# Four slots of raw weights and three of split parts, in place of three and four

## The diff under test

One slot of the split parts goes and one raw slot comes. The two constants also set how far ScalarE rounds ahead, which loads stand in front of the tables at the start, and which unit lies in which slot. Nothing else is changed.

```diff
 UNIT = 8
-RAW, SPLIT = 3, 4
+RAW, SPLIT = 4, 3
 UNIT_HALVES = (slice(0, 4 * 128), slice(4 * 128, 8 * 128))
```

## The computation

```python
def swiglu(h, w_gate, w_up, w_down):
    return (jax.nn.silu(h @ w_gate) * (h @ w_up)) @ w_down

def first_block(x, ...):
    for layer in range(DEPTH):
        ...
        m = mixer_block(h, positions, w_in[layer], ...)
        x = x + rms_norm(m, norm_mix_post[layer]).astype(x.dtype)
        h = rms_norm(x, norm_ffn_pre[layer])
        f = swiglu(h, w_ffn_gate[layer], w_ffn_up[layer], w_ffn_down[layer])
        x = x + rms_norm(f, norm_ffn_post[layer]).astype(x.dtype)
    return x
```

## Where the time went without the edit

| | before |
|---|---|
| median time, us | 2651.29 |
| the profiled execution, its own time, us | 2653.75 |
| its span, us | 2651.8 |
| TensorE busy, us (share) | 2606.7 (98%) |
| GpSimd busy, us (share) | 1663.5 (63%) |
| ScalarE busy, us (share) | 1340.4 (51%) |
| VectorE busy, us (share) | 1486.6 (56%) |
| mean granted TensorE clock | 0.998 |
| share of the 16 DMA engines taken by the data queue | 45.7% |

### One profiled run, no edit

One profiled execution on the slowest core, in us unless ns is written; L12 is line 12 of the kernel. 1 busy time (PEld: TensorE's weight loads), 2 busy tenths in 40 slices (PEclk: granted clock), 3 DMA queues, 4 the chain that ended last, 5 costly groups with the idle time before them and its releaser, 6 DMA issues.

```text
span 2651.8 us, 43046 instructions
## 1 busy us (share of the span) xinstructions
PE 2606.7 (98%) x15736; PEld 2245.5 (85%) x15736; DVE 1486.6 (56%) x2545; ACT 1340.4 (51%) x2671; POOL 1663.5 (63%) x1252
## 2 busy tenths in 40 slices
PE   8999999999999999999999999999999999999999
PEld 7998788889888887876788888888888889999888
DVE  6886532388654346865533233668654965235644
ACT  6475545556655553456334343442444575445654
POOL 5779788778887884422333345456554645558887
PEclk9999999999999999999999999999999999999999
DMA  6456676545767652221222223446542423335555
GB/s 212 139 186 208 210 239 192 166 131 160 250 211 222 183 178 93 88 64 56 64 72 76 76 88 111 135 143 226 203 134 85 139 81 112 101 118 161 169 181 161
DMA packets 216445, 386.24 MB, mean 146 GB/s; under 512 B 21952, under 2 KB 49856, under 8 KB 216256
## 3 DMA queue, kind: packets, MB, share of 16 engines
q1 hardware_dynamic: 216256, 383.66, 45.7%
HBM read 382.53 MB, written 1.05 MB: 145 GB/s over the span
## 4 chain that ended last, share of the span: by engine, by line
PE 43%; issue 33%; POOL 17%; DVE 4%; ACT 1%; DMA 1%; POOLq 0%; SPq 0%; DVEq 0%; ACTq 0%
POOL w_lo L1062 17%; PE bank L1127 12%; PE bank L1131 6%; PE bank L1111 5%; PE bank L1113 5%; PE bank L1112 5%; PE bank L1207 1%; PE bank L1676 1%; PE bank L1208 1%; PE bank L1209 1%; PE bank L1227 1%; PE bank L1649 1%; PE bank L1429 1%; PE bank L1343 0%; ACT w_hi L1730 0%
## 5 line engine op out<-in xcount | busy, mean ns | idle before, releaser
L1062 POOL TENSOR_TENSOR w_lo<-raw,w_hi 128x512 fp32r<-128x512 f32 x1248 | 1663.3, 1365 | 977.7 <-ACT w_hi L1730 976.7
L1730 ACT ACTIVATE w_hi<-raw 128x512 fp32r<-128x512 f32 x1248 | 718.8, 623 | 294.7 <-PE bank L1113 121.6
L1111 PE MATMUL bank<-hl,w_hi 128*128 128x256 f32 (+1 forms) x1920 | 661.0, 344 | 3.6 <-ACT rq_raw L1753 2.7
L1113 PE MATMUL bank<-hl,w_lo 128*128 128x256 f32 (+1 forms) x1920 | 646.4, 337 | 0.0
L1112 PE MATMUL bank<-hl,w_hi 128*128 128x256 f32 (+1 forms) x1920 | 646.2, 337 | 0.0
L1111 PEld LDWEIGHTS bank<-hl,w_hi 128*128 128x128 f32 x1920 | 365.2, 190 | 47.1 <-issue 4.5
L1112 PEld LDWEIGHTS bank<-hl,w_hi 128*128 128x128 f32 x1920 | 365.5, 190 | 40.5 <-issue 3.6
L1113 PEld LDWEIGHTS bank<-hl,w_lo 128*128 128x128 f32 x1920 | 365.2, 190 | 38.0
L1127 PE MATMUL bank<-hl,w_hi 128*128 128x512 f32 x1296 | 361.4, 395 | 0.8 <-POOL w_lo L1062 0.5
L1127 PEld LDWEIGHTS bank<-hl,w_hi 128*128 128x128 f32 x1296 | 221.6, 188 | 31.7 <-issue 3.1
L1131 PEld LDWEIGHTS bank<-hl,w_lo 128*128 128x128 f32 x1296 | 197.7, 188 | 27.6
(11 more groups left out here) (353 smaller groups left out, 4224.7 us busy)
## 6 DMA issues: line engine op xcount, KB each, us to landing
raw<-stream SPq DMA_DIRECT2D x1248, 256.0 KB, 3.0
mix<-stream SPq DMA_DIRECT2D x64, 512.0 KB, 4.7
spare_lo<-stream SPq DMA_DIRECT2D x16, 512.0 KB, 5.2
spare_hi<-stream SPq DMA_DIRECT2D x16, 512.0 KB, 5.7
xs<-x_rows SPq DMA_DIRECT2D x4, 256.0 KB, 5.0
xs<-ctx_rows SPq DMA_DIRECT2D x1, 1024.0 KB, 5.9
out_rows<-xs SPq DMA_DIRECT2D x8, 128.0 KB, 2.8
dec<-decay SPq DMA_DIRECT2D x1, 768.0 KB, 6.8
```

Of the source, the lines that this page charges most:

```text
L1062: nc.gpsimd.tensor_tensor(w_lo[:, unit % SPLIT, part], raw[:, unit % RAW, part], w_hi[:, unit % SPLIT, part], ALU.subtract).then_inc(lo_re ...
L1111: nc.tensor.matmul(acc, wh, x[:, 0, k, c0:c1], start=k == 0, stop=False)
L1113: last = nc.tensor.matmul(acc, wl, x[:, 0, k, c0:c1], start=False, stop=k == t.k - 1)
L1730: nc.scalar.activation(w_hi[:, n % SPLIT, part], raw[:, n % RAW, part], ACT.Copy).then_inc(hi_ready, 1)
```

## A guess before measuring

The prediction took TensorE to bound the kernel, with the weight stream only having to stay ahead of it. It summed 2651 + 15 for the lost split slot - 3 for fewer raw waits = 2663 us, range 2648 to 2690.

## On the chip

Run time went up by 2.6%.

| | before | after |
|---|---|---|
| median time, us | 2651.35 (4 runs) | 2722.15 (4 runs, 2719.11 to 2724.09) |
| ratio to before, 95% interval | | 1.0263 (1.025 to 1.0277) |
| the profiled execution, its span, us | 2651.8 | 2721.0 |
| TensorE busy | 98% | 96% |
| GpSimd busy | 63% | 61% |

What follows compares the result with a forecast made beforehand.

Steps and rivals of the forecast that it cites:

- The term of 15 us for the loss of a split slot: In both first-block layers and the last 200 us, about 150 units lose an estimated 0.1 us each: 15 us.
- ScalarE has one unit of time, 2.5 us, to deliver the next rounding, where it had two: In stretches of unbroken GpSimd work, ScalarE's other work and VectorE waits are also about 2.5 us.
- No loss in the wide stages of the first block: Wide stages, first block: with three split slots, a unit still has 2.6 us of slack left of 5.4.
- A loss of 0.1 us on each of 150 units in stretches where GpSimd runs without a break: Both first-block layers and the last 200 us: TensorE follows GpSimd closely, so late roundings cost an estimated 15 us.
- A credit of 3 us for fewer waits for raw weights: ScalarE's 55.3 us of raw-weight waits shrink; most lie ahead of TensorE's need, so only 3 us is gained.
- The rival of the prediction: Dense stretches: raw waits starve GpSimd; a fourth raw slot ends a fifth, about 2640 us; chance 0.12 of over 0.2% faster.

## Looking back

### Why the prediction was wrong, and what the time was lost on

The measured loss is 70.8 us (2651.35 to 2722.15); a loss of 12 us was forecast, with a range up to 39.

**Direction: right, and its size wrong by a factor of six.** The term of 15 us for the loss of a split slot was worked out from rates alone. The main cause of the outcome isn't a rate. ScalarE's instructions run in the order of its program, and the number of split slots sets where in that program each unit is rounded. The slots hold the units of weights whose high and low parts are ready for TensorE. With three slots the third of the three units that TensorE needs side by side behind a norm is rounded only after the norm's last row, 20 us after the rounding before it (1678.29 and 1698.88 us), and TensorE stands idle meanwhile: 12.4 us at one norm of the second block, 32.6 us at three of that kind, with 10 to 18 us at half clock around each. The slot for that unit was free all the while: moved ahead of the norm's rows, the rounding started without a wait. Moving that one rounding ahead of the rows at four norms, with nothing else changed, took the kernel from 2722.15 to 2675.95 us: 46 of the 71 us.

**The step that failed** is the one that this term rests on, "ScalarE has one unit of time, 2.5 us, to deliver the next rounding, where it had two". It looked for a close race in stretches where GpSimd runs without a break, and took for granted that ScalarE comes round within a few microseconds. It didn't ask how long ScalarE goes without a rounding. The trace of before showed it: GpSimd's longest idle time was 18.03 us, at one of these norms, and it was harmless only because three units lay ready for the three products at the time. The loss of 54 us at the second block's four norms stands in no term of the sum. Three units are used at once there, and with four slots the program happened to round all three ahead of the norm; with three slots it rounds only two.

**That it is the place in the program, not the missing memory, is shown.** With three raw and four split slots as before, but ScalarE rounding only as far ahead as three would allow and the loads ordered to match, the kernel took 2719.11 us; with three of each and the same order of instructions on every engine, 2719.05 us. The same waits of 32.6 us stood in both. The reverse holds too: with three slots and the rounding moved, those waits were gone. The slot is still a limit for the unit behind the three, which can't be rounded before one of the three is finished; that wait is 2.2 to 2.4 us at each of the three norms and stayed when the rounding was moved.

**No loss in the wide stages of the first block: right.** A unit takes 2.8 us there before and after: every second sum of a tile was read 5.59 us apart before (424.66 and 430.25 us) and is still, in the timeline of the kernel after:

```profile
427.62 0.69 DVE L2260 TENSOR_REDUCE ff_g<-bank 128x256 f32<-128x512 f32 x1 [1.48 <-PE bank L1127]
...
433.21 0.69 DVE L2260 TENSOR_REDUCE ff_g<-bank 128x256 f32<-128x512 f32 x1 [1.49 <-PE bank L1127]
```

Matched instruction by instruction, TensorE lost nothing between 332 and 464 us and 0.3 us between 796 and 928 us.

**A loss of 0.1 us on each of 150 units in stretches where GpSimd runs without a break: not found there.** In the stretch where GpSimd had run for 20 halves of units on end from 227.82 us, it now stops every six halves, for 0.3 to 0.8 us, since ScalarE comes late; the timeline of GpSimd in the kernel after:

```profile
230.92 7.57 POOL L1062 TENSOR_TENSOR w_lo<-raw,w_hi 128x512 fp32r<-128x512 f32 x6 [0.33 <-ACT w_hi L1730]
239.31 7.58 POOL L1062 TENSOR_TENSOR w_lo<-raw,w_hi 128x512 fp32r<-128x512 f32 x6 [0.82 <-ACT w_hi L1730]
247.69 7.75 POOL L1062 TENSOR_TENSOR w_lo<-raw,w_hi 128x512 fp32r<-128x512 f32 x6 [0.81 <-ACT w_hi L1730]
```

Matched instruction by instruction, TensorE lost nothing between 227.8 and 300 us: GpSimd's new gaps were hidden by what it had ready. What the first block did lose, about 11 us, lies elsewhere, in 17 single waits of TensorE for GpSimd of 0.3 to 1.9 us, 14.8 us together. The longest of them, and the idle time of GpSimd just ahead of it, in the kernel after:

```profile
946.88 15.05 POOL L1062 TENSOR_TENSOR w_lo<-raw,w_hi 128x512 fp32r<-128x512 f32 x12 [4.73 <-ACT w_hi L1730]
948.21 0.39 PE L1131 MATMUL bank<-hid,w_lo 128*128 128x256 f32 x1 [1.93 <-POOL w_lo L1062]
```

That their sum is close to the 15 us of the term is luck: they are not a small loss on each of many units. Outside the last norm, the last 200 us lost nothing.

**A credit of 3 us for fewer waits for raw weights: nothing of it showed.** Those waits fell from 55.3 to 2.4 us, and the kernel with three raw slots in place of four, at three split slots, took 2719.05 us against 2722.15, which is the same within their intervals. The rival of the prediction, a fourth raw slot that gives 2640 us, falls with it. Two kernels with three raw slots and the same order of instructions took the same time. Ahead of its roundings ScalarE waited 16.2 us for raw weights and 202.2 us for TensorE in the one with three split slots, and 61.7 and 61.5 us in the one with four: what it waits for changes, and the time doesn't.

**The clock was left out.** The mean granted clock fell from 0.998 to 0.988; over 2721 us, with levels of 2.4 and 1.2 GHz, that is about 65 us at 1.2 GHz, against 11 us before. Some 54 us of it lie around the second block's four norms, where the clock was 0.79, 0.70, 0.69 and 0.82 over 24 to 29 us and 1.00 before the change. At the norm where the third product waited 12.40 us it added about 3.4 us to 14.8 us of waiting. The Trainium skill, "TensorE: Matmul & The Clock Gate", section "What's actually happening", says that the throttled state is the default and activity releases it; the trace agrees: matmuls start 0.43 us apart behind the 12.40 us wait and 0.23 us apart later in the same products.

What stays open: the 24.7 us that remain with the rounding moved are about the rise of TensorE's waits for GpSimd (27.5 us against 3.3), of which 14.7 us lie in the first block, but no run removes those waits. Four raw with four split slots wasn't tried.

### What to carry to other kernels

When a ring between engines is made shorter, don't stop at rates: list for each place how many entries the consumer needs at once and how long the producer's program goes without making one. Either the slots cover both, or the entries that are used at once have to be made ahead of the pause. Where the producer's instructions are placed by the number of slots, taking a slot moves them, and a single instruction put back ahead of a long chain can bring back most of the loss (46 of 71 us here). An order of loads that is worked out from the same constants has to move with them, or a load whose slot is full holds up others in its queue (41 us here).

### What the runs showed of the hardware

A load that waited for a slot on SyncE's queue held up the loads behind it, which needed other slots. With four split slots, rounding one unit less ahead and the loads still ordered for the longer distance, two modulation loads stood behind seven raw loads that took 24 us to issue, and TensorE waited 15.0 us for them; over the whole kernel it waited 33.5 us at the line that uses modulation weights, and the time was 2760.23 us, in place of 2719.11 with the order of loads in step. The Trainium skill, "DMA: Bandwidth & Descriptors", section "Anatomy of one DMA — SWDGE (gpsimd) path", says that DMA engines don't wait for semaphores and that any wait is on the sequencer that issues; this trace agrees for the loads issued by SyncE. An idle gap of GpSimd of 18 us at the same norm was free before the change and cost TensorE 12.4 us of waiting after it, as it fell on the third unit and not on the fourth.
